# The sum of seven squared tiles moved ahead of the end of a stage, and the last tile's copy moved from ScalarE to VectorE

## The edit

Three edits. First, the ones-matmuls on `sq_sum` get a function of their own (`sum_earlier`), and it is called two input tiles before the end of the last output tile: `down`, `out2` and `out1` have six more matmuls of the last tile behind it. After `proj` it is called where the sum stood before. Second, the last tile of `down` and `out2` is copied out by VectorE (`last_copy`), once ScalarE has squared both halves, instead of by ScalarE after the new first input tile. Third, in the first block the residual of the last tile is formed in two halves, each squared as it is ready, and `sq_add` of the seventh tile stands ahead of it on VectorE.

```diff
@@ ScalarE: norm_in, y_out
                                 .then_inc(*done("x_high", (q, k, e), *([(q, k)] if e else [])))
-                        if last_copy:
-                            last_copy.pop()()
...
                 inverse_halves(("post", q))
-                last_copy.append(lambda: act.activation(y[:, m], acc[acc_of[t]][:], ACT.Copy)
-                                 .then_inc(*done("y_copied", (q, m), bank_of=t)))
...
-                    act.wait_ge(*after("residual", m))
-                    squares("res_sq", "first", m, h[:, m])
+                    if m < KT - 1:
+                        act.wait_ge(*after("residual", (m, 0)))
+                    squares("res_sq", "first", m, h[:, m], (lambda e: after("residual", (KT - 1, e))) if m == KT - 1 else None)
@@ VectorE
+            def last_copy(stage, q, y):
+
+                t = first_tile[stage] + KT - 1
+                v.wait_ge(*after("y_sq", (q, KT - 1, 1)))
+                v.tensor_copy(y[:, KT - 1], acc[acc_of[t]][:]).then_inc(*done("last_copied", q, bank_of=t))
...
-                        v.wait_ge(*after("y_copied", (q_post, KT - 2 if k == 0 else KT - 1)))
+                        v.wait_ge(*(after("y_copied", (q_post, KT - 2)) if k == 0 else after("last_copied", q_post)))
...
-                    v.scalar_tensor_tensor(h[:, m], acc[acc_of[t]][:], mod[:, 2 * KT + m, 0:1], h[:, m], ALU.mult, ALU.add)\
-                        .then_inc(*done("residual", m, bank_of=t))
-                    if m:
+                    for e, s in enumerate((slice(0, HALF), slice(HALF, SEQ)) if m == KT - 1 else (slice(0, SEQ),)):
+                        last = m < KT - 1 or e
+                        v.scalar_tensor_tensor(h[:, m, s], acc[acc_of[t]][:, s], mod[:, 2 * KT + m, 0:1], h[:, m, s], ALU.mult, ALU.add)\
+                            .then_inc(*done("residual", (m, e), bank_of=t if last else None))
+                    if 0 < m < KT - 1:
                         sq_add("res_sq", "first", m - 1)
+                    if m == KT - 2:
+                        sq_add("res_sq", "first", m)
...
                         for m in range(KT):
                             sq_add("y_sq", q, m)
+                        last_copy(("down", layer, s // 2), q, y_over_x)
@@ TensorE
+                        if in_last and m == tiles - 1 and k == k_tiles - 2:
+                            in_last()
...
-                    pe.wait_ge(*after("sq_added", (name, q, KT - 3 if by_product else KT - 2)))
                     halves = [slice(0, HALF), slice(HALF, SEQ)]
-                    for e, s in enumerate(halves):
-                        pe.matmul(bank[4 + e][:, 0:HALF], ones, sq_sum[:, s], start=True, stop=False)
                     if by_product:
+                        sum_earlier(name, q, KT - 3)
...
+            def sum_earlier(name, q, k):
+
+                pe.wait_ge(*after("sq_added", (name, q, k)))
+                for e in range(2):
+                    pe.matmul(bank[4 + e][:, 0:HALF], ones, sq_sum[:, e * HALF:e * HALF + HALF], start=True, stop=False)
...
+                        if m == KT - 1 and k == MIX_T - 2:
+                            sum_earlier("res_sq", "first", KT - 2)
...
-                        product(("down", layer, s // 2), KT, FT, act_hi, act_lo, "act", tile)
+                        product(("down", layer, s // 2), KT, FT, act_hi, act_lo, "act", tile, in_last=lambda: sum_earlier("y_sq", q, KT - 2))
```

More of the change, by code:

```diff
@@ L532, in _ @@
         def _(act):
-            cast, last_copy = [WHOLE_UNITS], []
+            cast = [WHOLE_UNITS]
             def high_parts(upto):
@@ L1621, in first_block_dve @@
                     v.wait_ge(*after("product", ("out1", m)))
-                    v.scalar_tensor_tensor(h[:, m], acc[acc_of[t]][:], mod[:, 2 * KT + m, 0:1], h[:, m], ALU.mult, ALU.add)\
-                        .then_inc(*done("residual", m, bank_of=t))
-                    if m:
+                    for e, s in enumerate((slice(0, HALF), slice(HALF, SEQ)) if m == KT - 1 else (slice(0, SEQ),)):
[3 more added lines that the diff above has]
+                    if 0 < m < KT - 1:
                         sq_add("res_sq", "first", m - 1)
+                    if m == KT - 2:
+                        sq_add("res_sq", "first", m)
                     if m == 1:
                         prepare_angles()
-                sq_add("res_sq", "first", KT - 1)
             def convolve(m):
@@ L1884, in _ @@
                             sq_add("y_sq", q, m)
+                        last_copy(("out2", layer), q, y_dyn)
                     else:
@@ L1915, in _, with product @@
         def _(pe):
-            def product(stage, tiles, k_tiles, hi, lo, source, key, after_first=None, leading=False, after_tile=None):
+            def product(stage, tiles, k_tiles, hi, lo, source, key, after_first=None, leading=False, after_tile=None, in_last=None):
                 leads = LEADS if leading else 1
@@ L2548, in _ @@
                         attention(layer)
-                        product(("out2", layer), KT, KT, xhi, xlo, "mix", lambda k: (layer, k))
+                        product(("out2", layer), KT, KT, xhi, xlo, "mix", lambda k: (layer, k), in_last=lambda: sum_earlier("y_sq", q, KT - 2))
                     else:
```

## What the kernel has to compute

```python
def rmsnorm_2(x, g):
    xf = x.astype(jnp.float32)
    y = xf * lax.rsqrt(jnp.mean(xf * xf, axis=-1, keepdims=True) + EPS)
    return (y * g.astype(jnp.float32)).astype(x.dtype)

def swiglu(x, w_gu, w_down):
    gate, up = jnp.split(x @ w_gu, 2, axis=-1)
    return (jax.nn.silu(gate) * up) @ w_down

# end of first_block
x = x + gate[:, None] * (x_mix @ w_out[i])
return rmsnorm(x, final_norm_w)

# one layer of second_block
h = h + 0.5 * rmsnorm_2(swiglu(rmsnorm_2(h, norm_g[0]), ffn1_gu, ffn1_down), norm_g[1])
z = rmsnorm_2(h, norm_g[2]) @ w_in
...
h = h + rmsnorm_2(mixed, norm_g[3])
h = h + 0.5 * rmsnorm_2(swiglu(rmsnorm_2(h, norm_g[4]), ffn2_gu, ffn2_down), norm_g[5])
gate = jax.nn.sigmoid(rmsnorm_2(h, norm_g[6]) @ ple_gate)
h = h + rmsnorm_2((p_i @ ple_proj) * gate, norm_g[7])
```

## Where the time went without the edit

| | |
|---|---|
| Time, median of 3 runs | 2652.19 us (2651.94 to 2652.38) |
| The profiled execution's own time | 2652.66 us |
| Its span, first to last instruction | 2650.9 us |
| TensorE busy | 2595.4 us, 98% of the span |
| Weight loads on TensorE | 2086.4 us, 79% |
| VectorE busy | 1107.6 us, 42% |
| ScalarE busy | 990.8 us, 37% |
| GpSimd busy | 1238.9 us, 47% |
| Mean granted TensorE clock | 0.997 of full speed |

### One profiled run, no edit

How to read it: one execution, slowest core, us unless ns; L and a number is a source line. 1 busy time by engine, 2 the same in 40 slices (tenths; PEclk the granted TensorE clock), 3 DMA queues, 4 the chain that set the end, 5 groups by cost and what they waited for, 6 DMA issues and landing times.

```text
span 2650.9 us, 33657 instructions
## 1 busy us (share of the span) xinstructions
PE 2595.4 (98%) x12448; PEld 2086.4 (79%) x12448; DVE 1107.6 (42%) x1715; ACT 990.8 (37%) x1476; POOL 1238.9 (47%) x1632
## 2 busy tenths in 40 slices
PE   7999999999999999999999999999999999999997
PEld 3788777778888887778888887888888778888886
DVE  6688666534221048735221046222018655222015
ACT  5223323534233244444332245332234465222334
POOL 1224377555555544135555454555544315555543
PEclk9999999999999999999999999999999999999999
DMA  7222211232332322122333332233322202333332
GB/s 275 80 64 88 59 44 40 79 96 88 96 97 94 104 94 64 41 64 93 98 96 95 96 95 88 95 96 99 100 88 86 64 28 86 102 96 96 95 97 78
DMA packets 63814, 234.24 MB, mean 88 GB/s; under 512 B 7360, under 2 KB 8000, under 8 KB 63168
## 3 DMA queue, kind: packets, MB, share of 16 engines
q1 hardware_dynamic: 61056, 222.33, 26.5%
q10 hardware_dynamic: 2624, 10.00, 1.0%
HBM read 230.00 MB, written 2.10 MB: 88 GB/s over the span
## 4 chain that ended last, share of the span: by engine, by line
PE 92%; DVE 4%; issue 1%; ACT 1%; POOL 1%; DMA 0%; ACTq 0%; DVEq 0%; POOLq 0%
PE banks L1965 23%; PE banks L1955 22%; PE banks L1956 22%; PE banks L2336 2%; PE banks L2342 2%; PE banks L2337 2%; PE banks L2035 1%; PE banks L2125 1%; PE banks L2457 1%; PE banks L2406 1%; PE banks L2408 1%; PE banks L2407 1%; POOL wlo L444 1%; PE banks L1991 1%; DVE banks L1164 1%
## 5 line engine op out<-in xcount | busy, mean ns | idle before, releaser
L444 POOL TENSOR_TENSOR wlo<-raw,whi 128x256 fp32r<-128x256 f32 x1584 | 1158.8, 764 | 1339.9 <-ACT whi L544 1339.8
L1955 PE MATMUL banks<-xhi,whi 128*128 128x512 f32 x1920 | 753.1, 392 | 1.8 <-DVE z L1857 1.8
L1956 PE MATMUL banks<-xhi,wlo 128*128 128x512 f32 x1920 | 748.1, 390 | 0.0
L1965 PE MATMUL banks<-xlo,whi 128*128 128x512 f32 x1952 | 733.4, 392 | 1.6 <-DVE xlo L1172 1.6
L544 ACT ACTIVATE whi<-raw 128x1024 fp32r<-128x1024 f32 x396 | 415.4, 1054 | 351.7 <-PE banks L1965 340.2
L1965 PEld LDWEIGHTS banks<-xlo,whi 128*128 128x128 f32 x1952 | 365.7, 188 | 82.1 <-issue 3.8
L1955 PEld LDWEIGHTS banks<-xhi,whi 128*128 128x128 f32 x1920 | 360.4, 188 | 80.7 <-DVE z L1857 2.7
L1956 PEld LDWEIGHTS banks<-xhi,wlo 128*128 128x128 f32 x1920 | 360.5, 188 | 76.1 <-issue 1.9
L1965 PE MATMUL banks<-act_lo,whi 128*128 128x512 f32 x704 | 274.2, 389 | 0.0
L1956 PE MATMUL banks<-act_hi,wlo 128*128 128x512 f32 x704 | 274.2, 389 | 0.0
L1955 PE MATMUL banks<-act_hi,whi 128*128 128x512 f32 x704 | 274.1, 389 | 0.0
(11 more groups left out here) (443 smaller groups left out, 3218.4 us busy)
## 6 DMA issues: line engine op xcount, KB each, us to landing
raw<-in_stream SPq DMA_DIRECT2D x396, 512.0 KB, 3.5
ada_raw<-in_stream SPq DMA_DIRECT2D x24, 512.0 KB, 6.7
h<-in_x ACTq DMA_DIRECT2D x2, 2048.0 KB, 9.5
out<-h SPq DMA_DIRECT2D x4, 512.0 KB, 2.6
ctx_raw<-in_ctx ACTq DMA_DIRECT2D x1, 1024.0 KB, 13.6
dft_t<-in_dft_t ACTq DMA_DIRECT2D x1, 1024.0 KB, 5.1
ple_raw<-in_ple ACTq DMA_DIRECT2D x2, 512.0 KB, 3.4
mixpar<-in_mixpar ACTq DMA_DIRECT2D x2, 384.0 KB, 3.7
```

Source lines behind the costliest of these rows:

```text
L444: piece = pool.tensor_tensor(wlo[:, i, s], raw[:, i, s], whi[:, i, s].bitcast(F32), ALU.subtract)
L1955: pe.matmul(acc[acc_of[t]][:], whi[:, u % SLOTS, i], x_h, start=(k == 0), stop=False, skip_group_check=split)
L1956: pe.matmul(acc[acc_of[t]][:], wlo[:, u % SLOTS, i], x_h, start=False, stop=False, skip_group_check=split)
L1965: mm = pe.matmul(acc[acc_of[t]][:], whi[:, u % SLOTS, i], x_l, start=False, stop=(k == k_tiles - 1), skip_group_check=leading and m < leads)
```

## Expected

The prediction took the chain to be TensorE for 92% of the span, leaving it at nine seams, seven of them changed. Its terms, 4.44 − 0.53 − 0.38 = +3.5 us, gave 2655.7 us, range 2653.6 to 2657.5.

## Measured

The edit hardly moved the run time (+0.13%).

The changed kernel takes 2655.30 us (median of 20 runs, 2654.55 to 2656.56), the kernel before 2651.80 (20 runs, 2650.28 to 2652.98): 3.5 us more, a ratio of 1.0013 with a 95% interval of 1.0007 to 1.0019. The forecast was +3.5 us.

What follows compares the result with a forecast made beforehand.

Steps and rivals of the forecast that it cites:

- The sum pays its full length ahead: Six `down` and `out2` stages: the moved sum of seven tiles still costs 0.86 us, making M 0.86 later.
- R: Seam moment: start of the next stage's matmul with its second input tile, from where TensorE was taken to run without waiting.
- M: Seam moment: start of the stage's last matmul, predicted 0.86 us later with the sum moved ahead.
- S waits for the square: Six second-block seams: the last tile's sum waits for ScalarE's half square, until M + 0.86 us.
- S: Seam moment: start of the last tile's sum, previously M + 1.09 us at six seams and M + 2.80 in the first block.
- The shown weight load, 0.11: Last tile's sum at the seams: after a wait its matmuls also show their weight load, 0.11 us more.
- no 0.11: Rival at the seams: the weight load is pulled ahead, so the restart costs nothing extra; +2.8 us, 2655.0, chance 0.17.
- The copy: Six second-block seams: VectorE's copy costs nothing; the two first `down` seams lose TensorE's wait for ScalarE's copy, −0.53 us.
- The first block: First block's seam: sum moved ahead and residual in halves put the last tile's sum at 594.56 against 594.94, −0.38 us.
- the swallowed sum: Rival: the moved sum runs inside the last output tile for nothing; −2.5 us, 2649.7, chance 0.06.
- the falling clock: Rival: TensorE's longer idle time at seams lowers its clock; over +5.3 us from two falls, +13.7 at six, chance 0.06.
- the late copy: Rival: VectorE's copy takes over 1.4 us, delaying the first scaling at six seams; 1.7 us gives over +5.3, chance 0.03.

Runs made afterwards that it cites:

- sum_only: The kernel before with only the sum of seven tiles moved ahead in `down` and `out2`; ScalarE still copies, first block unchanged: 2655.82 us, ratio 1.0017.
- after_no_sum: The changed kernel with the sum of seven tiles left out in `down` and `out2`: 2650.16 us, ratio 0.9995 to the kernel before.
- sum_back: The changed kernel with the sum of seven tiles again after the last matmul in `down` and `out2`: 2650.72 us, ratio 0.9998 to the kernel before.
- copy_only: The kernel before with only VectorE's copy of the last tile of `down` and `out2` in place of ScalarE's: 2651.72 us, ratio 0.9998.
- copy_twice: The changed kernel with VectorE's copy of the last tile made twice, one after the other: 2655.69 us, ratio 1.0016 to the kernel before.
- halves_apart: The changed kernel with all sums of seven back at the seams, their second half behind the last tile's first-half sum: 2649.44 us, ratio 0.9991 to the kernel before.
- before_no_sum: The kernel before with the sum of seven tiles left out in `down` and `out2`: 2650.77 us, ratio 0.9998.

## Looking back

### Why the prediction was right, point by point

**The sum pays its full length ahead.** Predicted 0.86 per seam. Measured from R to the next M: the four `gu` and `down` stretches are longer by 0.86 to 0.91, the two with `out2` by 0.97 and 1.11. The latter hold `in2` and the attention as well, and 0.2 of the 1.11, in layer 1, is not the sum but what the copy's gain gives back in `in2`; with the sum moved and ScalarE's copy (sum_only) that stretch is 0.90 longer than before. after_no_sum gives all of the sum back.

**S waits for the square.** Predicted M + 0.86, measured 0.87 at all six.

**The shown weight load, 0.11.** R − S is 6.79 to 6.82 at all six seams, against 6.70 where line 2012 had not waited. Where nothing waits, the load runs ahead of its matmul (sum_back, 957.17 against 957.39); where the matmul waits for the squares, the load started with the signal, at all six seams. The Trainium skill, "TensorE: Matmul & The Clock Gate", section "Step-by-step: what each phase is for", has weight loads pulled ahead of matmuls in flight; sum_back's rows agree, and the rival that the prediction drew from it, no 0.11, did not come about. In the kernel's list the wait stands ahead of the load as well as of the matmul; a load put ahead of the wait was not tried.

**The net of the six seams.** Predicted +0.74 each, 4.44. sum_only alone came out 4.5 above the kernel before; its trace adds 0.9 per stage and takes off 0.1 per seam, 4.6 in all from the first block's M to the end.

**The copy.** Free on VectorE with 1.4 us of room predicted; it took 0.69 and left 0.79. Gain −0.53 predicted; at the two seams −0.54 (copy_only), but with what `in2` gives back about −0.3. Here the prediction was wrong: it took TensorE to run on from R without a wait, but in layer 1's `in2` TensorE waited 0.85 us for VectorE before the change already.

**The first block.** S' predicted 1.45 us after the new M and 0.11 for the waited start. Measured 1.50, and R − S 5.87 against 5.76. So −0.38 was predicted, and with a sum of 0.88 ahead it is −0.31 by the traces: 8.56 to 7.37 for R − M.

**The rivals.** after_no_sum refutes the swallowed sum. The windows above refute the falling clock: 1.00 granted at all seven seams, at the widest old one with TensorE idle for 1.21 us of 10. copy_twice refutes the late copy: even two copies fit.

What was sized a little small is the sum's cost inside a stage, 0.88 rather than 0.86, and the seam of 0.03 in layer 0, which was 0.05. By the traces the parts are +4.6 (the six sums), −0.3 (the copies) and −0.3 (the first block), about +4.1 together, as the traces of before and after say directly; all three terms were off to the same side. So the mechanism was right, but that +3.5 met +3.5 is partly luck: the interval of the ratio reaches from +1.9 to +5.0 us and holds both. The prediction's chances outside ±0.2% add up to 0.12, while its cases give them 0.11 at most.

### What to carry to other kernels

Before work is moved out of a seam, look at what the engine would do there instead. Here the work stood in time in which TensorE had to wait for the squares, so 0.86 us of it cost 0.12, and in the dense stage ahead of it the same work cost its full length. Where such work is still too long for its cover, divide it so that only what fits stands ahead of the wait, and put the rest behind the first half's result, as in halves_apart (0.12 us less at each seam by the traces). A gain at a seam counts only as far as the next wait leaves it: of the 0.49 us that the copy gave, 0.2 went into a wait for VectorE in the stage behind. An add that is queued behind a later instruction of its engine, as the seventh tile's was in the first block, is likely worth moving by itself, since the sum stood idle for it for 1.44 us; no run moved it without the half residuals.

### What the runs showed of the hardware

The start of the kernel differs from execution to execution by up to 1.9 us, more than any edit here but the move of the six sums. In the traces of before, copy_only, sum_only and before_no_sum, whose instructions are the same up to the end of the first block, M there is at 592.14, 591.40, 590.71 and 590.24 us. Two single profiles would not have given the sign of a change of 1 us; the distances inside a seam, which agree to 0.03 us but for the one seam of copy_twice, did.
